# Scan: where VectorE forms M in the pairs that hold a C tile

## The edit

In a pair that holds a C tile, VectorE's sum of the two halves of M and its product with CB stand ahead of that tile's taps, instead of behind them. B's taps stay where they were.

```diff
                 for name in names:
-                    if name[0] in ("B", "C"):
+                    if name[0] == "B":
                         conv_taps(name)
                 ve.wait_ge(cb_done, g + 1)
                 ve.wait_ge(ed_ready, 2 * (i + 1))
...
                 ve.wait_ge(m_ready, 2 * i + 1)
                 V.tensor_tensor(Dm[:, 0:2, :], Dm[:, 0:2, :], CB[:, None, :].broadcast_to([P, 2, SEQ]), ALU.mult)\
                     .then_inc(m_ready, 1)
+                for name in names:
+                    if name[0] == "C":
+                        conv_taps(name)
                 if i in LATE_ROUND:
                     gated_low(i - 1)
                     ve.wait_ge(rdyB, i)
```

## What the kernel has to compute

```python
xBC = jax.nn.silu(depthwise_conv_centred(xBC, conv_w, conv_b))
...
CB = jnp.einsum("bclgn,bcsgn->bgcls", Cc, Bc)
M = CB[:, :, None] * jnp.exp(segsum(A))
y_diag = jnp.einsum("bgrcls,bcsgrp->bclgrp", M, X)
...
y = y_fwd + y_bwd + ssd_D.astype(jnp.float32)[:, None] * xf
return rms_norm(y * jax.nn.silu(z), ssd_norm_w)
```

## The kernel as it stood

| what | value |
|---|---|
| median of three runs | 1626.38 us (1626.2 to 1628.1) |
| the profiled execution | 1628.56 us |
| its span | 1626.7 us |
| TensorE matmul busy | 1577.5 us (97%) |
| VectorE busy | 989.8 us (61%) |
| ScalarE busy | 759.6 us (47%) |
| GpSimd busy | 794.5 us (49%) |

### One profiled run, no edit

How to read it: one execution, slowest core, us unless ns; L and a number is a source line. 1 busy time by engine, 2 the same in 40 slices (tenths; PEclk the granted TensorE clock), 3 DMA queues, 4 the chain that set the end, 5 groups by cost and what they waited for, 6 DMA issues and landing times. The chain is left out here.

```text
span 1626.7 us, 23635 instructions
## 1 busy us (share of the span) xinstructions
PE 1577.5 (97%) x8181; PEld 1294.5 (80%) x8181; DVE 989.8 (61%) x1317; ACT 759.6 (47%) x1386; POOL 794.5 (49%) x578
## 2 busy tenths in 40 slices
PE   7899999999999999999999999999999999999997
PEld 5778888888787888887878888888888778777776
DVE  4798888888459797587251321212288864657662
ACT  4675676677434544223343332324477645433332
POOL 0555666566646410356644444444654466334424
PEclk9999999999999999999999999999999999999999
DMA  7434433433322200467423333333332333212202
GB/s 314 121 123 124 130 116 112 137 124 115 104 80 78 53 27 1 145 239 256 149 73 97 97 98 96 98 93 102 91 92 83 93 104 104 72 46 53 65 21 90
DMA packets 76389, 171.29 MB, mean 105 GB/s; under 512 B 8256, under 2 KB 8640, under 8 KB 72832
## 3 DMA queue, kind: packets, MB, share of 16 engines
q1 hardware_dynamic: 68976, 133.09, 27.9%
q10 hardware_dynamic: 7312, 36.83, 6.4%
HBM read 167.67 MB, written 2.23 MB: 104 GB/s over the span
## 5 line engine op out<-in xcount | busy, mean ns | idle before, releaser
L594 POOL TENSOR_TENSOR w_lo<-w_raw,w_hi 128x512 fp32r<-128x512 f32 x457 | 664.9, 1476 | 598.3 <-ACT w_hi L638 597.6
L1149 PE MATMUL bank<-a_hi,w_hi 128*128 128x512 f32 x1040 | 415.0, 399 | 7.1 <-DVE a_lo L1782 2.5
L1151 PE MATMUL bank<-a_hi,w_lo 128*128 128x512 f32 x1040 | 406.8, 391 | 0.0
L1150 PE MATMUL bank<-a_lo,w_hi 128*128 128x512 f32 x1040 | 406.6, 391 | 0.0
L638 ACT ACTIVATE w_hi<-w_raw 128x512 fp32r<-128x512 f32 x457 | 263.0, 620 | 145.9 <-PE bank L1151 128.7
L1149 PE MATMUL bank<-b_hi,w_hi 128*128 128x512 f32 x600 | 236.3, 394 | 2.0 <-DVE gate_silu L2282 2.0
L1149 PEld LDWEIGHTS bank<-a_hi,w_hi 128*128 128x128 f32 x1040 | 196.2, 189 | 52.3 <-issue 7.7
L1151 PE MATMUL bank<-b_hi,w_lo 128*128 128x512 f32 x600 | 234.5, 391 | 0.0
L1150 PE MATMUL bank<-b_lo,w_hi 128*128 128x512 f32 x600 | 234.2, 390 | 0.0
L1151 PEld LDWEIGHTS bank<-a_hi,w_lo 128*128 128x128 f32 x1040 | 196.2, 189 | 42.3
L1150 PEld LDWEIGHTS bank<-a_lo,w_hi 128*128 128x128 f32 x1040 | 196.4, 189 | 41.6 <-issue 1.9
(11 more groups left out here) (350 smaller groups left out, 2419.5 us busy)
## 6 DMA issues: line engine op xcount, KB each, us to landing
w_raw<-ws SPq DMA_DIRECT2D x457, 256.0 KB, 2.7
cs_rows<-cs_scratch ACTq DMA_DIRECT2D x16, 1024.0 KB, 5.1
ada_piece<-ada ACTq DMA_DIRECT2D x16, 1024.0 KB, 5.2
ada_piece<-ada SPq DMA_DIRECT2D x8, 1024.0 KB, 17.1
x_stream<-x SPq DMA_DIRECT2D x2, 1024.0 KB, 8.3
x_stream<-x ACTq DMA_DIRECT2D x1, 2048.0 KB, 8.7
out<-x_stream SPq DMA_DIRECT2D x8, 256.0 KB, 2.2
rope_table<-rope ACTq DMA_DIRECT2D x1, 512.0 KB, 3.2
```

The source lines that it names most:

```text
L594: nc.gpsimd.tensor_tensor(wlo[b][:, :], raw[n % RAW_RING][:, :], r32(whi[b][:, :]), ALU.subtract)\
L1149: mm(out, lh, rh, start=first, stop=False)
L1150: mm(out, lh, rl, start=False, stop=False)
L1151: return mm(out, ll, rh, start=False, stop=last)
```

## Forecast, written ahead of the run

The prediction took nearly gapless TensorE to bound the scan, so only its gaps counted. 2 x 2.15 us lost less 1.0 gained made it about 3.3 us slower: 1629.7 us, range 1627.2 to 1631.6.

## Measured

The kernel became slower: 1635.47 us in the median of five runs (1632.87 to 1635.88), against 1627.01 us before in five runs (1626.2 to 1628.49). The medians lie 8.5 us apart. The text counts with 6.2 us. The profiled execution after took 1632.87 us, the shortest of the five, with a span of 1631.0 us. TensorE's matmuls are busy for 1580.9 us (97%), VectorE for 988.6 us.

A forecast was written before the change was run, and what follows sets the result against it.

The forecast's parts named there:

- Pair 3's gain: Pair 3, after the z tile: M ready some 4 us earlier, so TensorE's 0.99 us wait goes; 1.0 us gained.
- Pairs 7 and 11, forecast at 2.1 to 2.2 us each: Pairs 7 and 11: taps pushed back 2.4 us hold z's bank, 0.4 us to spare; z starts 2.1 to 2.2 us later.
- TensorE would win nothing back: Later in pairs 7 and 11: no room to regain the delay, because the products of y follow z directly.
- The sum: Whole kernel: 2 x 2.15 us lost in pairs 7 and 11, 1.0 us gained in pair 3, about 3.3 us slower.
- only what moves TensorE's gaps counts: In the scan: TensorE is nearly gapless, so only changes to its gaps alter the time; no size of its own.
- the strongest rival: Pairs 7 and 11: delay gives weights and ScalarE a lead, later gaps repay it; 1625.4 us; no separate chance given.

## Looking back

### Why the prediction was right in its mechanism and short in its size

**The main cause.** In pairs 7 and 11 the z tile takes the PSUM bank that VectorE's taps of the C tile read, since three banks go round and two so tiles lie between. With M put first, the taps start 2.4 us later, and TensorE stands 1.95 and 1.96 us in front of z, released by the last tap. Counted on the matmuls, z starts 2.11 and 2.25 us later against before. With ScalarE copying the C tile out of its bank first, and VectorE's order unchanged, both waits were gone and the kernel took 1627.55 us, against 1629.24 us in 27 runs of the kernel before beside it; with M ahead of the taps in pairs 7 and 11 alone it took 1635.61 us. By the Trainium skill (PSUM — Partial Sum Buffer, section "PSUM bank collisions raise a hardware error") a semaphore has to guard PSUM by bank and quadrant, or more simply by whole banks, and not by address. This kernel guards whole banks, so no run shows a collision, only the wait that the guard brings.

**Pair 3's gain, forecast at 1.0 us: right.** With M ready ahead of the C taps, TensorE's gap of 0.99 us in front of the products of y, which wait for M, went: -1.03 us in the trace; with the change in pair 3 alone, TensorE ran 1.05 us ahead from there, and 0.93 us at the end. By time alone that kernel's gain is not clear of the noise (ratio 0.9992, up to 1.0001).

**Pairs 7 and 11, forecast at 2.1 to 2.2 us each, for the bank that the late taps still hold: right.** They measured 2.11 and 2.25 us in the trace after. That TensorE would win nothing back was right too: behind 480 us TensorE's waits come to 21.7 us in the trace before and in the trace after.

**The sum, 2 x 2.15 lost less 1.0 gained, about 3.3 us: this step failed,** not in the terms that it had but in one that it put at nothing. It held that only what moves TensorE's gaps counts, and so took a wait to cost its own length. The waits less pair 3's gain came to 3.3 us in the trace (2.11 + 2.25 - 1.03), as forecast. Over the runs, the span times the mean granted clock, an estimate of the span with the clock at its full level throughout, rose by 3.5 us. But the kernel became 6.2 us slower by the ratio. The excess goes with TensorE's granted clock. What is left of the span, an estimate of what the lower level took, was 15.7 us after, against 13.4 us before (standard errors 0.7 and 0.3 us): 2.3 of the 5.8 us between the mean spans. With the waits taken away by the copy it was 13.2 us (0.8).

In the profiled execution after, the clock fell to 0.50 behind the wait in pair 11, that is from 2.4 to 1.2 GHz, for 3.4 us, and the matmuls lost 1.59 us more; behind the equal wait in pair 7 it stayed at 1.00. What the engine did before the fall was to stand for 1.96 us amid work without gaps. The Trainium skill (TensorE: Matmul & The Clock Gate, section "What's actually happening") says that the clock gate grants more or less according to how busy TensorE has been, with two levels; the levels here, 0.50 and 1.00, agree.

When TensorE filled its waits in pairs 7 and 11 with products that nobody uses, z came just as late but the kernel took 1632.13 us, against 1635.61 us with the waits left empty, and the whole difference lay in the clock's share, 11.9 against 15.3 us.

**What stays open.** That a wait sets off the lower level is seen in one trace, behind one of its two waits, and not shown beyond it. With the change in pairs 7 and 11 alone, three of six runs lost no more to the clock than before, 13.1 us, and three lost 16.3 to 18.0 us; the traced execution had no fall behind either wait but one at 1425 to 1437 us, far behind the scan. The filled waits don't settle it: they brought the clock's share 1.5 us below that of the kernel before, and in their trace a stretch at the lower level right behind the scan, which the kernel before has too, is missing. So the excess is shown to be the clock's and to come with the waits, but not where in each run the clock falls, nor why.

**The range and the strongest rival.** The range of 1627.2 to 1631.6 us was drawn round the waits alone, so it was too low. It was also counted from 1626.38 us, the median of three runs, where 27 later runs of the same kernel had 1629.24 us; if the runs after stood on that level, as the ratio suggests, about half of the 5.8 us between the forecast of 1629.7 us and the measured 1635.47 us is the base, and not the change. The way to the other side, in which the delay is paid back later and only pair 3's gain remains, did not occur: TensorE was 3.67 us behind in the z tile of pair 11 and still 4.11 us behind far after the scan, from 823.58 us on. A time like that came only where the bank was given back early, and there was no delay to pay back. The profiled execution alone would have misled: its span is only 4.3 us above before, since it began the scan 1.25 us ahead of the traced execution before. Its wait there for a tile of VectorE was 0.18 us instead of 1.27 us, and the first modulation weights had kept TensorE for 1.78 us instead of 4.33 us; whether the one brought the other stays open.

### What to carry to other kernels

When the readers of a PSUM bank are put later, count forward through the ring to the next tile that takes the bank. The slack is the time from the reader's end to that tile's start (here 0.4 us), and what a delay has beyond it (here 2.4 us less 0.4 us) appears on TensorE even if nothing else needs the reader. A new wait of TensorE amid dense work can cost more than its length, as one did here: read the granted clock behind it, and compare span times mean clock over many runs rather than one trace. Here the move pays in the one pair without so tiles behind the C tile, by 1.0 us in the trace. A copy out of the bank, 0.58 us of ScalarE, took both waits away.

### What the runs showed of the hardware

After a wait of 1.96 us, between matmuls that otherwise follow every 0.23 us, the granted clock fell to 0.50 for 3.4 us; after one of 1.95 us in the same execution it did not, nor after the two in the execution with the change in pairs 7 and 11 alone.

VectorE's taps took 0.62 us for the first one from the SBUF copy, against 0.81 us from the bank. Of the eight later taps from the copy six took about 0.75 us, as from the bank (0.749 us in the median, 0.753 us at most). The first of the four in each pair took 1.66 us: from 245.88 to 247.54 us in pair 7 and from 340.71 to 342.37 us in pair 11. Both times GpSimd was running its subtraction of weights, to 246.99 and 341.82 us, and the tap ended 0.55 us after it. After the change without the copy, a tap from the bank that ran beside the same subtraction (240.18 to 242.73 us) was not longer. That the subtraction delays the tap was not tried.
